# A hybrid attention layer on 8 cores: tile 0's squares from natural rows, rotary keys copied out of PSUM, idle products at the start, another order of loads and DVE steps

## The chip, the cores and the metric

The kernel runs on 8 cores of one Trainium2 chip, four on each of two dies. Each core makes the output of 128 of the 1,024 tokens; the cores exchange nothing. The time is the device time of the slowest core in microseconds (us).

## What is computed

One layer of a streaming encoder, for `x` of 1 x 1024 x 2048 in float32. The input is normed and projected; three groups of heads mix the frames (a sliding window with sinks, a latent attention with rotary keys, a cross attention to 256 memory tokens); gated, they go through `w_o` and are added to `x`.

```python
def hybrid_layer(x, mem, positions, g_in, w_in, ...):
    h = rms_norm(x, g_in)
    (a_q, a_k, a_v, a_gate, b_cq, b_ckv, b_kr, b_gate, m_q, m_gate) = jnp.split(h @ w_in, points, axis=-1)
    qa, ka = rope(rms_norm(a_q, a_g_q), positions), rope(rms_norm(a_k, a_g_k), positions)
    out_a = swa_sink_attention(qa, ka, a_v, a_sinks) * jax.nn.silu(a_gate)
    qb = rms_norm(b_cq, b_g_cq) @ b_w_q_up             # 4 heads: 128 columns + 64 rotary ones
    kvb = rms_norm(b_ckv, b_g_ckv) @ b_w_kv_up         # 4 heads: keys 128, values 128
    kb_rope = rope(rms_norm(b_kr, b_g_k_rope), positions)   # the rotary keys, one head for all
    out_b = mla_attention(...) * jax.nn.silu(b_gate)
    out_m = memory_cross_attention(qm, km, vm) * jax.nn.silu(m_gate)
    return x + jnp.concatenate([out_a, out_b, out_m], -1) @ w_o
```

## The kernel before

All large products are made in three parts. ScalarE (ACT) copies an operand to a rounded high part (`high`, `x_high`, `kvr_high`), VectorE (DVE) subtracts it from the raw one and leaves the low part (`low`, `x_low`, `kvr_low`), and TensorE (PE) multiplies high by high, low by high and high by low (`three`, lines 1462 to 1466). Every instruction stream is written out by hand: SP issues the loads, GpSimd (POOL) makes the roots and gains, and each engine takes its steps in program order, waiting on semaphores.

Tiles: each core goes over all 8 tiles of 128 tokens, t = 0 to 7, its own first, for the latent keys and values. A tile of `x`, transposed, comes in two halves x(t,0) and x(t,1) of 512 KB each, into 3 buffers. A tile is 16 steps of three products with `w_kvr` (256 latent and 64 rotary columns) into one PSUM bank. ACT's `latent_out(t)` copies the latent out of the bank and squares it; POOL's `latent_root` makes the roots; PE turns the latent (`turn_latent`), multiplies it up (`up`, 12 products of 512 columns), and DVE norms the keys (`key_sum`, `key_norm`), which PE turns in the next but one tile (`turn_keys`). Between these steps stand the weight pieces of the other projections, 119 pieces of 512 KB: `EARLY[t]` in the middle of tile t, `LATE[t]` behind it, piece 39 (`XEND`) and all later ones after the last tile. Pieces 39 to 57 are of the B gate (bg), the memory keys (mk) and so on. SP loads the pieces into 6 buffers (`w_raw`), later into more.

What the change touches:

- The mean square of each token, from the untransposed ("natural") rows: `load_natural(t, h)` brings half a tile to `xn`, ACT's `natural_square` (line 713) squares and sums it, POOL's `token_mean` adds the halves. For tile 0 no natural rows are loaded: ACT's `own_square` (line 720) squares the transposed tile, PE's `own_sums` (line 1757) sums over partitions by 8 products with a vector of ones in front of each half of tile 0, and `own_sums_out` (line 724) copies the sums.
- The low parts of x(0,0) and x(0,1) lie in the `w_raw` buffers 0 and 1, which therefore take weights only when tile 0 is through. SP (line 527 on) issues, for t = 1, the load of x(2,1), which waits until the first half of tile 1 has been used; then it waits for tile 0 and issues pieces 0 to 3; then natural(1,0), x(3,0), natural(1,1), pieces 4 and 5; for t = 2, x(3,1) and so on.
- The rotary keys: ACT squares them out of PSUM (line 738), and DVE's `kr_norm(t)` (line 1181) reads them again from the PSUM bank, so the bank is free when `kr_normed` has counted it. For t >= 3 PE waits for the norm of tile t - 2 before it begins (line 1766).
- DVE's order. For tile t: `low` of `EARLY[t]`, `latent_low(t-1)`, `x_low(t+1,0)`, `low` of `LATE[t]`, `key_keep(t-2)`, `x_low(t+1,1)`, `key_sum`, `kr_norm`, `key_norm` of t - 1, and at the end of t = 1, 2 and 3 the three parts of `angles` (the angles for the rotary tables, six operations in the middle part). After the tiles: line 1388 on.
- The gains (`rows`, 1,072 floats copied to all partitions): 96 of them in the first loads, the rest at t = 3.

Of the kernel before, what the change touches and what calls it, by code (L numbers as in the profile page):

```python
# [81 lines left out]
def piece_slots():  # L82
# [19 lines left out]
XEND = 39  # L102

# [61 lines left out]
def layer(nc, io):  # L165
    with ExitStack() as ctx:
# [20 lines left out]
        def inside(start, size):  # L187
# [16 lines left out]
        invf, g_kr, g_aq, g_ak, g_cq, g_mq, g_qr, g_mk, sinks = (  # L204
# [267 lines left out]
        def _(sp):  # L472
# [98 lines left out]
        def _(pool):  # L571
# [75 lines left out]
            pool.wait_ge(own_squared, 2)  # L647
# [1272 lines left out]
```

## Time and profile before

| | us |
|---|---|
| median of 3 runs | 365.58 (365.25 to 401.25) |
| profiled execution | 364.34 |
| span of its slowest core (core 4) | 362.2 |
| spans of the 8 cores | 357.1 to 362.2 |
| TensorE busy | 332.9 (92%) |
| VectorE / ScalarE / GpSimd busy | 263.3 / 240.5 / 71.1 |
| loaded and stored | 89.64 MB, 247 GB/s on average |

Sizes of the loads, as the page has them: `own_raw` (the transposed own tile) 2 x 512 KB, `kvr_raw` 4 x 640 KB, a half of `x_raw`, `xn` or `mem_raw` and a piece of weights 512 KB each (0.524 MB), `up_raw` 1,024 KB, `rows` 48 KB and 488 KB, `masks` 72 KB, `posi` 4.5 KB.

The profile is of one execution, on its slowest core. A row of the timeline gives the start and duration of an instruction, or of several merged ones, and in brackets how long its engine had been idle and what ended that. Products overlap: the spacing of their starts, not their duration, is what one costs. The granted clock is a share of 2.4 GHz.

### The profile page before, as it was taken

To read this page: it belongs to the slowest core of one execution; us is meant where nothing else is said; L and a number is where in the kernel's file an instruction comes from. 1 tells how busy PE (TensorE), PEld (TensorE's weight loads), DVE (VectorE), ACT (ScalarE), POOL (GpSimd) and SP (SyncE) were. 2 spreads that over 40 slices of the span, in tenths; PEclk is the share of its full clock that TensorE was granted. 3 is DMA by queue.
4 is the path that set the end of the run, shared out by engine and by line. 5 is a ranking of instruction groups with operands and counts; after the bars stand their busy time and mean duration, and the time that the engine had idled before them with its cause. 6 is when DMAs were issued, how large, how long until landed. Compare 5 with 4: busy or idle time off the path is not lost.

```text
span 362.2 us, 5948 instructions; the slowest of 8 cores (357.1 to 362.2 us)
## 1 busy us (share of the span) xinstructions
PE 332.9 (92%) x1762; PEld 276.5 (76%) x1762; DVE 263.3 (73%) x374; ACT 240.5 (66%) x390; POOL 71.1 (20%) x92
## 2 busy tenths in 40 slices
PE   0999968999999999998688999999999989999995
PEld 0999847988899978886567548668888768878884
DVE  0755867778673396785799797497666679989992
ACT  3865664777682597657988496363575786868770
POOL 0055131625341133534162100010000000000000
PEclk9999996999999999999999999999999999999999
DMA  6966997989946778799987755265354999999961
GB/s 177 330 206 196 315 311 275 300 301 276 314 172 214 241 262 250 228 284 316 327 296 258 233 152 153 82 230 202 116 178 149 290 311 339 342 340 328 314 237 52
DMA packets 25103, 89.64 MB, mean 247 GB/s; under 512 B 3312, under 2 KB 3440, under 8 KB 24816
## 3 DMA queue, kind: packets, MB, share of 16 engines
q1 hardware_dynamic: 24928, 89.24, 75.9%
q8 instruction: 15, 0.25, 0.3%
q14 instruction: 16, 0.13, 0.2%
q10 hardware_dynamic: 144, 0.02, 0.1%
HBM read 88.20 MB, written 1.05 MB: 246 GB/s over the span
## 4 chain that ended last, share of the span: by engine, by line
PE 72%; DMA 8%; DVE 7%; ACT 6%; issue 5%; POOL 1%; ACTq 0%; DVEq 0%; POOLq 0%; SPq 0%
PE ps L1464 20%; PE ps L1466 19%; PE ps L1465 19%; DMA x_raw<-in_xT 4%; PE ps L1636 2%; PE ps L1635 2%; DMA w_raw<-in_w 2%; PE ps L1661 2%; DMA own_raw<-in_xoT 2%; ACT w_hi L693 1%; PE ps L1760 1%; DVE w_lo L1055 1%; PE ps L1652 1%; DVE mem_lo L1061 1%; DVE spare_lo L1055 1%
## 5 line engine op out<-in xcount | busy, mean ns | idle before, releaser
L1055 DVE TENSOR_TENSOR w_lo<-w_raw,w_hi 128x1024 fp32r<-128x1024 f32 x70 | 83.4, 1227 | 18.9 <-ACT w_hi L693 18.4
L693 ACT ACTIVATE w_hi<-w_raw 128x1024 fp32r<-128x1024 f32 x70 | 71.1, 1054 | 17.6 <-DMA w_raw<-in_w 14.5
L1464 PE MATMUL ps<-w_hi,win_hi 128*128 128x512 f32 (+1 forms) x160 | 60.9, 380 | 6.7 <-DVE w_lo L1055 5.6
L1465 PE MATMUL ps<-w_hi,win_lo 128*128 128x512 f32 (+1 forms) x160 | 59.0, 369 | 0.0
L594 POOL TENSOR_TENSOR rr<-ss,mhalf 128x1 f32<-128x1 f32 (+5 forms) x35 | 34.7, 995 | 81.7 <-DVE ss L1110 35.9
L1466 PE MATMUL ps<-w_lo,win_hi 128*128 128x512 f32 (+1 forms) x134 | 48.8, 365 | 0.0
L1464 PE MATMUL ps<-kvr_hi,x_hi 128*128 128x320 f32 x128 | 42.8, 335 | 5.3 <-DVE kr_all L1183 5.3
L1464 PEld LDWEIGHTS ps<-w_hi,win_hi 128*128 128x128 f32 x160 | 30.2, 189 | 14.9 <-issue 10.5
L1466 PE MATMUL ps<-kvr_lo,x_hi 128*128 128x320 f32 x128 | 41.2, 322 | 0.0
L1465 PE MATMUL ps<-kvr_hi,x_lo 128*128 128x320 f32 x112 | 35.5, 317 | 0.0
L1465 PEld LDWEIGHTS ps<-w_hi,win_lo 128*128 128x128 f32 x160 | 30.2, 189 | 4.3
L1464 PEld LDWEIGHTS ps<-kvr_hi,x_hi 128*128 128x128 f32 x128 | 25.8, 201 | 6.3 <-issue 5.9
L1061 DVE TENSOR_TENSOR x_lo<-x_raw,x_hi 128x1024 fp32r<-128x1024 f32 x14 | 17.2, 1229 | 17.5 <-ACT x_hi L706 17.5
L1466 PEld LDWEIGHTS ps<-w_lo,win_hi 128*128 128x128 f32 x134 | 25.3, 189 | 4.1
L1464 PE MATMUL ps<-w_hi,mem_hi 128*128 128x512 f32 x64 | 26.2, 409 | 0.2 <-issue 0.2
L1466 PEld LDWEIGHTS ps<-kvr_lo,x_hi 128*128 128x128 f32 x128 | 25.6, 200 | 0.0
L1464 PE MATMUL ps<-w_hi,mixT_hi 128*128 128x512 f32 x64 | 25.1, 392 | 0.5 <-DVE spare_lo L1055 0.5
L1465 PE MATMUL ps<-w_hi,mem_lo 128*128 128x512 f32 x64 | 25.0, 391 | 0.0
L1465 PE MATMUL ps<-w_hi,mixT_lo 128*128 128x512 f32 x64 | 24.9, 389 | 0.0
L1055 DVE TENSOR_TENSOR spare_lo<-spare_raw,w_hi 128x1024 fp32r<-128x1024 f32 x16 | 19.3, 1220 | 5.4 <-ACT w_hi L693 5.0
L1465 PEld LDWEIGHTS ps<-kvr_hi,x_lo 128*128 128x128 f32 x112 | 21.9, 196 | 0.3
L706 ACT ACTIVATE x_hi<-x_raw 128x1024 fp32r<-128x1024 f32 x14 | 14.7, 1053 | 10.1 <-DMA x_raw<-in_xT 8.2
(271 smaller groups left out, 692.9 us busy)
## 6 DMA issues: line engine op xcount, KB each, us to landing
w_raw<-in_w SPq DMA_DIRECT2D x80, 512.0 KB, 6.1
spare_raw<-in_w SPq DMA_DIRECT2D x22, 512.0 KB, 6.8
more_raw<-in_w SPq DMA_DIRECT2D x17, 512.0 KB, 12.0
x_raw<-in_xT SPq DMA_DIRECT2D x14, 512.0 KB, 6.0
xn<-in_x_rows SPq DMA_DIRECT2D x14, 512.0 KB, 7.2
kvr_raw<-in_w_kvr SPq DMA_DIRECT2D x4, 640.0 KB, 10.9
mem_raw<-in_memT SPq DMA_DIRECT2D x4, 512.0 KB, 9.3
xn<-in_mem_rows SPq DMA_DIRECT2D x4, 512.0 KB, 5.4
```

Source lines behind the costliest of these rows:

```text
L594: return g.tensor_tensor(rr[s, a:b], ss[s, a:b], mhalf[s].to_broadcast([mhalf[s].shape[0], b - a]), ALU.pow)
L693: ins = a.activation(w_hi[:, n % SPLIT, :], piece_raw(n), ACT.Copy)
L706: a.activation(hi_of(unit), raw_of(unit), ACT.Copy).then_inc(x_hi_ready, 1)
L1055: ins = v.tensor_tensor(piece_lo(n), piece_raw(n), w_hi[:, n % SPLIT, :].bitcast(F32), ALU.subtract)
L1061: v.tensor_tensor(lo_of(unit), raw_of(unit), hi_of(unit).bitcast(F32), ALU.subtract).then_inc(x_lo_ready, 1)
L1464: mm(out, a_hi, b_hi, start=start, stop=False)
L1465: mm(out, a_lo, b_hi, start=False, stop=False)
L1466: return mm(out, a_hi, b_lo, start=False, stop=stop)
L1635: mm(ps[:, 4 + half, :], qT[:, h, :], knT[:, h, keys], start=True, stop=False)
L1636: ins = mm(ps[:, 4 + half, :], qrT[0:BR, h, :], krT[0:BR, keys], start=False, stop=True)
L1652: ins = turn(ps[:, 6 + k // 4, k % 4 * P:(k % 4 + 1) * P], b_p[:, h % 2, k * P:(k + 1) * P], ident[:])
L1661: ins = mm(ps[:, 3, h * BV:(h + 1) * BV], b_pT[:, k, :], vB[:, k, h * BV:(h + 1) * BV], start=(k == 0), stop=(k == TT - 1))
```

## The change

1. Natural rows of tile 0 are loaded and squared as those of other tiles, in tile 1's loop on ACT; `own_square`, `own_sums` and `own_sums_out` are gone, and with them POOL's wait for the squares.
2. The low parts of tile 0 lie in `w_raw` buffers 4 and 5. SP issues pieces 0 to 3 at the start of t = 1, ahead of x(2,1) and without a wait; pieces 4 and 5 come as before.
3. All of `rows` is loaded in the first loads; the order inside it is another.
4. ACT copies the rotary keys out of PSUM (`c_kept` now counts two for each tile) and squares the copy; DVE norms the copy; PE's waits for a free bank are on `c_kept`.
5. 14 products of the identity with itself stand ahead of TensorE's first tile (`WARM`).
6. DVE: the middle part of `angles` moves from the end of t = 2 to t = 3, behind `latent_low(2)`; the scaling of the sinks to t = 3. `q_norm(1)` moves behind the low part of piece 39, `latent_low(7)` ahead of the memory half at piece 41, `key_sum(7)` ahead of the one at piece 45, `key_norm(7)` from piece 47 to 46, `aq_sum` from 42 to 46, the first `aq_norm` from 49 to 50. POOL takes the roots of the last keys and the memory queries ahead of the window queries'. Two semaphores shared by memory queries and keys become four.

```diff
+WARM = 14
 def lo_of(unit):
     if kind == "x" and t == 0:
-        return w_lo[:, h, :].rearrange("p (k s) -> p k s", k=KT // 2)
+        return w_lo[:, RAW - 2 + h, :].rearrange("p (k s) -> p k s", k=KT // 2)
 # SP
     sp.dma_start(up_raw[:], io["w_kv_up"]).then_inc(up_loaded, 16)
-    sp.dma_start(rows[:, 0:SOON_ROWS], io["rows"][:, 0:SOON_ROWS].to_broadcast([P, SOON_ROWS])
-                 ).then_inc(rows_loaded, 16)
+    load_natural(0, 0)
     load_x(2, 0)
+    load_natural(0, 1)
+    sp.dma_start(rows[:], io["rows"].to_broadcast([P, rows.shape[-1]])).then_inc(rows_loaded, 16)
     sp.dma_start(posi[:], io["positions"]).then_inc(consts_loaded, 16)
     sp.dma_start(masks[:], io["masks"]).then_inc(consts_loaded, 16)
     for t in range(1, TT):
+        if t == 1:
+            for n in range(RAW - 2):
+                load_w(n)
         if t + 1 < TT:
             load_x(t + 1, 1)
-        if t == 1:
-            sp.wait_ge(x_used, 2)
-            for n in range(4):
-                load_w(n)
...
-        for n in range(4, RAW) if t == 1 else range(*LATE[t]):
+        if t == 1:
+            sp.wait_ge(x_used, 2)
+        for n in range(RAW - 2, RAW) if t == 1 else range(*LATE[t]):
             load_w(n if t == 1 else n + RAW)
-        if t == 3:
-            sp.dma_start(rows[:, SOON_ROWS:], io["rows"][:, SOON_ROWS:].to_broadcast([P, rows.shape[-1] - SOON_ROWS])
-                         ).then_inc(rows_loaded, 16)
 # POOL
-    pool.wait_ge(own_squared, 2)
     latent_root(TT - 1)
-    root(S_AQ, S_AQ + AH, aq_ms, 1, aq_root)
     key_root(TT - 1)
-    root(S_MQ, S_MQ + MH, mqk_ms, 1, mq_root)
+    root(S_MQ, S_MQ + MH, mq_ms, 1, mq_root)
+    root(S_AQ, S_AQ + AH, aq_ms, 1, aq_root)
 # ACT
     def latent_out(t):
         a.activation(c_nat[:, t % 2, :], ps[:, X_BANK(t), 0:BKVR], ACT.Copy).then_inc(c_kept, 1)
-        a.activation(kr_all[:, t, :], ps[:, X_BANK(t), BKVR:BKVR + BR], ACT.Square, scale=BR ** -0.5,
+        a.activation(kr_all[:, t, :], ps[:, X_BANK(t), BKVR:BKVR + BR], ACT.Copy).then_inc(c_kept, 1)
+        act.wait_ge(c_kept, 2 * t + 2)
+        a.activation(junk[:, 0:BR], kr_all[:, t, :], ACT.Square, scale=BR ** -0.5,
                      accum_out=ss[:, S_KR + t:S_KR + t + 1]).then_inc(kr_squared, 1)
-        act.wait_ge(c_kept, t + 1)
+        act.wait_ge(kr_squared, t + 1)
         a.activation(junk[:], c_nat[:, t % 2, :], ACT.Square, scale=BKVR ** -0.5,
     x_high(("x", 0, 0))
-    own_square(0)
...
     x_high(("x", 0, 1))
-    own_square(1)
-        if t >= 3:
+        if t >= 1 and t != 2:
             natural_square(t - 1, 0)
             natural_square(t - 1, 1)
 # DVE
     def kr_norm(t):
-        v.scalar_tensor_tensor(out=kr_all[:, t, :], in0=ps[:, X_BANK(t), BKVR:BKVR + BR],
+        v.scalar_tensor_tensor(out=kr_all[:, t, :], in0=kr_all[:, t, :],
         latent_low(t - 1)
+        if t == 3:
+            angles(1)
...
-        if t == 7:
-            q_norm(1)
-        if 1 <= t <= 3:
+        if t in (1, 3):
             angles(t - 1)
     for n in range(XEND, NPIECE):
         low(n)
+        if n == XEND:
+            q_norm(1)
+        if n == T_KEYS + 2:
+            latent_low(TT - 1)
+        if n == T_UP + SOON:
+            key_sum(TT - 1)
+        if n == T_UP + SOON + 1:
+            key_norm(TT - 1)
         if n in T_MEM:
             x_low(UNITS[T_MEM.index(n) - 4])
-        if n == T_KEYS + 2:
-            latent_low(TT - 1)
-        if n == XEND + 3:
+        if n == XEND + 7:
             aq_sum()
-        if n == T_UP + SOON:
-            key_sum(TT - 1)
-        if n == T_UP + SOON + 2:
-            key_norm(TT - 1)
-        if n in (T_AQ - 7, T_AQ - 3):
+        if n in (T_AQ - 6, T_AQ - 3):
             aq_norm(n == T_AQ - 3)
 # PE
     pe.wait_ge(pool_consts, 3)
+    for i in range(WARM):
+        mm(ps[:, 5, 0:P], ident[:], ident[:], start=True, stop=True)
     for t in range(TT):
         if t >= 3:
-            pe.wait_ge(kr_normed, t - 1)
+            pe.wait_ge(c_kept, 2 * (t - 1))
         for k in range(KT):
-            if t == 0 and k % 8 == 0:
-                own_sums(k // 8)
```

## Rows read from the trace of the kernel before

**Rows 1.** The page: busy time (share) and instructions of each engine.
```profile
PE 332.9 (92%) x1762; PEld 276.5 (76%) x1762; DVE 263.3 (73%) x374; ACT 240.5 (66%) x390; POOL 71.1 (20%) x92
```

**Rows 2.** Windows: length, busy us (instructions) by engine, granted clock, DMA share, GB/s.
```profile
0.00:20.00 20.00, 10.81 (x57) 10.84 (x58) 9.57 (x18) 12.99 (x23) 0.75 (x8) 1.00 0.84 256
25.00:30.00 5.00, 5.00 (x36) 4.80 (x35) 4.24 (x5) 3.96 (x5) 4.50 (x5) 1.00 0.02 5
30.00:33.50 3.50, 3.50 (x19) 3.05 (x19) 0.98 (x1) 0.99 (x5) 2.77 (x5) 1.00 0.98 270
30.00:52.20 22.20, 20.25 (x109) 17.25 (x108) 14.41 (x20) 13.07 (x25) 6.96 (x13) 1.00 0.98 304
55.00:60.00 5.00, 3.91 (x15) 3.90 (x16) 3.25 (x10) 2.41 (x3) 1.04 (x1) 0.50 1.00 340
60.00:80.00 20.00, 20.00 (x110) 18.07 (x109) 15.42 (x21) 13.85 (x22) 8.72 (x9) 0.97 0.81 271
```

**Rows 3.** Timeline of SP: the issue of x(2,1).
```profile
27.40 0.33 SPq L477 DMA_DIRECT2D x_raw<-in_xT  x1
```

**Rows 4.** Timeline of TensorE: products with ones, tile 3's start, piece 10.
```profile
9.19 3.54 PE L1760 MATMUL ps<-ones,xn 128*128 128x2 f32 x16 [9.19 <-ACT xn L721]
...
56.09 0.61 PE L1464 MATMUL ps<-kvr_hi,x_hi 128*128 128x320 f32 x1 [5.32 <-DVE kr_all L1183]
...
81.57 0.47 PE L1464 MATMUL ps<-w_hi,win_hi 128*128 128x512 f32 x1 [0.57 <-DVE w_lo L1055]
```

**Rows 5.** Timeline of ACT: high parts of x(2,1) and x(3,1); up_out(3)'s first step.
```profile
33.63 1.06 ACT L706 ACTIVATE x_hi<-x_raw 128x1024 fp32r<-128x1024 f32 x1 [1.53 <-DMA x_raw<-in_xT]
...
52.34 1.06 ACT L706 ACTIVATE x_hi<-x_raw 128x1024 fp32r<-128x1024 f32 x1 [3.31 <-DMA x_raw<-in_xT]
...
92.76 0.60 ACT L754 ACTIVATE k_nat<-ps 128x512 f32<-128x512 f32 x1 [0.81 <-PE ps L1466]
```

**Rows 6.** Timeline of DVE: x_low(2,1), key_keep(0), x_low(3,1), angles(1), low(4-6), low(10-12).
```profile
34.80 1.23 DVE L1061 TENSOR_TENSOR x_lo<-x_raw,x_hi 128x1024 fp32r<-128x1024 f32 x1 [3.81 <-ACT x_hi L706]
...
49.28 0.74 DVE L1122 TENSOR_SCALAR knT<-ps,cols 128x512 f32<-128x512 f32 x1
53.50 1.22 DVE L1061 TENSOR_TENSOR x_lo<-x_raw,x_hi 128x1024 fp32r<-128x1024 f32 x1 [3.48 <-ACT x_hi L706]
...
57.56 0.30 DVE L1086 TENSOR_SCALAR cq_junk<-cq 128x288 f32<-128x288 f32 x1
...
60.56 3.50 DVE L1055 TENSOR_TENSOR w_lo<-w_raw,w_hi 128x1024 fp32r<-128x1024 f32 x3 [0.17 <-DVE sin L1087]
...
80.20 3.49 DVE L1055 TENSOR_TENSOR w_lo<-w_raw,w_hi 128x1024 fp32r<-128x1024 f32 x3
```

**Rows 7.** Timeline of DVE: memory half, latent_low(7), aq_sum, low(48), end of first maximum.
```profile
174.96 1.22 DVE L1061 TENSOR_TENSOR mem_lo<-mem_raw,mem_hi 128x1024 fp32r<-128x1024 f32 x1 [1.87 <-ACT mem_hi L706]
176.10 0.41 DVE L1100 TENSOR_TENSOR cT_lo<-ps,cT_hi 128x256 fp32r<-128x256 f32 x1
...
180.69 1.21 DVE L1169 TENSOR_REDUCE ss<-a_sq 128x16 f32<-128x1024 f32 x1
...
194.46 1.22 DVE L1055 TENSOR_TENSOR w_lo<-w_raw,w_hi 128x1024 fp32r<-128x1024 f32 x1
...
206.90 0.15 DVE L1228 TENSOR_SCALAR st<-st 128x1 f32<-128x1 f32 x1
```

**Rows 8.** Timeline of TensorE: turn_keys(7), the first scores, the first turned probabilities.
```profile
193.40 0.63 PE L1483 MATMUL ps<-ident,k_nat 128*128 128x128 f32 x4 [1.07 <-DVE k_nat L1114]
...
198.86 1.02 PE L1635 MATMUL ps<-knT,qT 128*128 128x512 f32 x2
...
211.28 1.06 PE L1652 MATMUL ps<-ident,b_p 128*128 128x128 f32 x8 [0.73 <-ACT b_p L914]
```

**Rows 9.** Timeline of ACT: turned memory queries, table load for the first exponential.
```profile
206.54 0.60 ACT L891 ACTIVATE mqT<-ps 128x512 f32<-128x512 f32 x1 [3.28 <-PE ps L1612]
...
208.38 1.28 ACT L914 ACT_TABLE_LOAD   x1
```

More of the change, by code:

```diff
@@ L138 @@
 KM_BANKS = (6, 7)
-ROWS = (("invf", 32), ("b_g_k_rope", BR), ("a_g_q", AD), ("a_g_k", AD), ("b_g_cq", BQR), ("m_g_q", MD),
-        ("b_g_q_rope", BR), ("m_g_k", MD), ("sinks", AH))
-SOON_ROWS = 32 + BR
+ROWS = (("a_g_q", AD), ("a_g_k", AD), ("b_g_cq", BQR), ("m_g_q", MD), ("invf", 32),
+        ("b_g_q_rope", BR), ("b_g_k_rope", BR), ("m_g_k", MD), ("sinks", AH))
 def wait(e, sem, value):
@@ L203, in layer @@
         ends = np.cumsum([n for _, n in ROWS])
-        invf, g_kr, g_aq, g_ak, g_cq, g_mq, g_qr, g_mk, sinks = (
+        g_aq, g_ak, g_cq, g_mq, invf, g_qr, g_kr, g_mk, sinks = (
             rows[:, int(e) - n:int(e)] for e, (_, n) in zip(ends, ROWS))
@@ L675, in _ @@
                 token_root(MEM0 + t)
-            root(S_KM, S_KM + 2 * MH, mqk_ms, 2, km_root)
+            root(S_KM, S_KM + 2 * MH, km_ms, 1, km_root)
         @block.scalar
@@ L715, in natural_square @@
                 u = NAT[(i, h)]
[L716 removed]
+                act.wait_ge(xn_loaded[u % XN], 16 * (u // XN + 1))
                 a.activation(xn[:, u % XN, :], xn[:, u % XN, :], ACT.Square, scale=D ** -0.5,
                              accum_out=sx[:, 2 * i + h:2 * i + h + 1]).then_inc(xn_summed, 1)
[L720 to L727 removed]
             def col(kind, t=0):
@@ L886, in mq_out @@
                 act.wait_ge(acc_free["mq"], 1)
-                a.activation(mqT[:].rearrange("p h s -> p (h s)"), mq[:], ACT.Square, scale=MD ** -0.5).then_inc(mqk_squared, 1)
+                a.activation(mqT[:].rearrange("p h s -> p (h s)"), mq[:], ACT.Square, scale=MD ** -0.5).then_inc(mq_squared, 1)
             def mqT_keep():
@@ L1347, in _ @@
                     x_low(("x", t + 1, 0))
+                if t == 3:
+                    dve.wait_ge(rows_loaded, 16)
+                    do(v.tensor_scalar(sinks_s[:], sinks, 1.0 / SCALE_A, None, ALU.mult))
                 if t == 6:
@@ L1378, in _ @@
                 if t == 4:
-                    dve.wait_ge(rows_loaded, 32)
-                    do(v.tensor_scalar(sinks_s[:], sinks, 1.0 / SCALE_A, None, ALU.mult))
-                if t == 4:
                     cq_norm()
-                if t == 7:
-                    q_norm(1)
-                if 1 <= t <= 3:
+                if t in (1, 3):
                     angles(t - 1)
@@ L1755, in turn_mixed @@
                 ins.then_inc(mix_turned, 1)
-            def own_sums(h):
-                pe.wait_ge(own_squared, h + 1)
-                for k in range(KT // 2):
-                    ins = mm(ps[:, 7, 2 * h:2 * h + 2], xn[:, h, k * P:(k + 1) * P], ones[:], start=(k == 0),
-                             stop=(k == KT // 2 - 1))
-                ins.then_inc(own_summed, 1)
             pe.wait_ge(pool_consts, 3)
+            for i in range(WARM):
+                mm(ps[:, 5, 0:P], ident[:], ident[:], start=True, stop=True)
             for t in range(TT):
                 if t >= 3:
-                    pe.wait_ge(kr_normed, t - 1)
+                    pe.wait_ge(c_kept, 2 * (t - 1))
                 for k in range(KT):
-                    if t == 0 and k % 8 == 0:
-                        own_sums(k // 8)
                     if k % 8 == 0:
@@ L1885 @@
                                 f(b_g_k_nope).T, f(b_g_ckv)[0].reshape(2, P).T], 1),
-        "rows": np.concatenate([(10000.0 ** (-np.arange(0, AD, 2, dtype=np.float64) / AD)).astype(np.float32)[None],
-                                f(b_g_k_rope), f(a_g_q), f(a_g_k), f(b_g_cq), f(m_g_q), f(b_g_q_rope), f(m_g_k),
+        "rows": np.concatenate([f(a_g_q), f(a_g_k), f(b_g_cq), f(m_g_q),
+                                (10000.0 ** (-np.arange(0, AD, 2, dtype=np.float64) / AD)).astype(np.float32)[None],
+                                f(b_g_q_rope), f(b_g_k_rope), f(m_g_k),
                                 f(a_sinks)[0].reshape(AKV, AJ).T.reshape(1, AH)], 1),
```

43 lines of the change are left out of this document (14 added, 29 removed).

## The prediction

> **What bounds the kernel now.** I read the page first. TensorE works 332.9 of 362.2 us [rows 1], so only about 29 us can be won by order, and a part counts only where TensorE waits or where something makes it wait. Next I read the windows of the slowest core for such places. Two lie where the change acts: the front (to about 82 us) and the passage from the last tiles to the memory pieces (165 to 211 us).
>
> In the front, look at DMA. It moves 256 GB/s on average over the first 20 us, then 5 GB/s from 25 to 30 us, then 304 GB/s from 30 to 52.2 [rows 2]. The hole is SP's: its next issue, x(2,1), waits until tile 1 has used a buffer and comes at 27.40 [rows 3]; weights w0 to w3, 2.1 MB, stand behind it in SP's program. Who pays is seen at 56.09: TensorE stood 5.32 us for the rotary norm of tile 1 [rows 4], and the granted clock of 55 to 60 us is 0.50, the 1.2 GHz level [rows 2]. The chain of waits leads further back. The norm is DVE's, queued behind x_low(3,1), and that followed ACT's x_high(3,1), which began at 52.34 after 3.31 us of waiting for DMA [rows 5, 6].
>
> The wait that ends last is, however, not that of 56.09. From 53.50 DVE does x_low(3,1), the keys of tile 1, then six operations for the angles (57.56 to 60.56) and only then low(4) to low(6) [rows 6]. low(4) ends near 61.8. Had TensorE started tile 3 at 50.8, it would have been through its first half by 54.7 and have stood before piece 4 until 61.8. At 81.57 it waits for DVE again, 0.57 us, for low(10), which started at 80.20 [rows 4, 6]. So the front is DVE's queue, hung up on the landing of an x half. That is what I compute.
>
> **The change, part by part: the front.**
>
> *The queue of loads.* DMA no longer stops at 25 us, but more stands ahead of x(2,1). In the new order, in MB: own 1.05, kvr 2.62, x(1,0) and x(1,1) 1.05, up 1.05, natural(0,0) 0.52, x(2,0) 0.52, natural(0,1) 0.52, all rows 0.55, positions and masks 0.08, w0 to w3 2.10, and x(2,1) itself 0.52: 10.59 (sizes from the table above). The first 20 us move 20 x 0.256 = 5.12 [rows 2]. The rest, 5.47, at 0.304 MB/us takes 18.0 us: 38.0 us, if landing kept to the order.
>
> It doesn't. x(2,1) of before was first in an empty queue (0.52 MB), and landed, at about 33.5, when 3.5 x 0.270 = 0.95 MB had been moved: 0.42 more. x(3,1) was eleventh (5.77 MB) and landed, at about 52.2, when 22.2 x 0.304 = 6.75 had: 0.98 more [rows 2, 5]. With the one the new landing is 39.4, with the other 41.2. I take the middle, 40.3: the new queue is as deep as that of x(3,1), but its stream runs on without a start.
>
> The Trainium skill, in "DMA: Bandwidth & Descriptors", section "Queues, rings and completion order", says that each DMA engine takes its descriptors in ring order, but that completion isn't first in, first out per issuing engine. By ring order alone the sum below would be 2.3 us shorter; the two landings show the surplus, so the rows decide.
>
> Before, ACT began x_high(2,1) at 33.63 [rows 5]. Now it is 40.4. Its low part was there at 36.0, in time for TensorE; now it comes at 42.8, and TensorE stands 5 to 7 us inside tile 2 instead of the 5.32 before tile 3, and again comes back at half clock. The 24 products of this half take 24 x 0.26 = 6.2 us at that pace (15 products in 3.91 us of work in 55 to 60) instead of 24 x 0.14 = 3.4 (36 products in 25 to 30) [rows 2]; with up(1) behind them TensorE is at piece 0 near 52. low(0), in DVE's order, is ready at about the same time, so half clock costs nothing more here.
>
> *DVE's chain from there.* Call A the start of x_high(2,1). x_low(2,1) started at A + 1.17 (34.80), and key_keep(0) ended at A + 16.4 (50.02) [rows 5, 6]; the orders in between are the same in both kernels. Then x_low(3,1) had to wait until 53.50. Now x(3,1), six loads of 0.52 behind x(2,1), at 13.73 MB, lands by 20 + (13.73 + 0.98 - 5.12)/0.304 = 51.5, before A + 16.4 = 56.8: this wait of 3.48 is gone. From the start of x_low(3,1) to that of the angles it is 57.56 - 53.50 = 4.06; the angles (60.56 - 57.56 = 3.00) no longer lie in front. So low(4) starts at A + 20.5 = 60.9, against 60.56.
>
> From low(4) to low(10) it was 80.20 - 60.56 = 19.64 us. Now angles(1) (3.00) and the scaling of the sinks (one small operation, 0.2) lie in between. DVE is idle for 20 - 15.42 = 4.6 us in 60 to 80 [rows 2], about 1 of it behind POOL's root. So they cost between nothing, if they fill idle time, and 3.2, if none; as 3.5 is left to fill, I take 0.2. low(10) starts at A + 40.3 = 80.7 instead of 80.20: the front loses 0.5 us. With landings of 39.4 and 41.2 it wins 0.4 or loses 1.4; with none of the angles hidden, 3.0 more.
>
> *What this wait covers.* The products with ones (the first 16 took 3.54 us [rows 4], the others follow the same squares) and ACT's two squares go. TensorE gets through tile 0 earlier, by 3.5 us at most, but it then stands for x(2,1), so I count nothing; were x(2,1) in time, this would count. Of the 14 idle products, four of the shape took 0.63 us [rows 8], so they end by about 6 us even at half clock, some 5 us before the first real product; after a pause of 5.32 us the clock was at 0.50 [rows 2, 4]. I count nothing for them, nor a loss, as nothing is queued behind them so early. The natural rows of tile 0 cost ACT two squares in tile 1's loop, queued before latent_out(1): at 7.34 MB the second lands near 29, so they end near 31, and POOL's mean of tile 0 with them, some 5 us later than now. Who needs it is key_sum(0), behind x_low(2,1), not before 42.7. Without that cover it would cost up to 5.
>
> *Rotary keys out of PSUM.* ACT gets one more copy of 64 columns per tile and two waits on its own results. Behind it stand x_high(t+1,1) and up_out(t-1); before up_out ACT sat idle 0.81 us for TensorE [rows 5]. The copy lies in that idle time and costs nothing; were it more than 0.81, each tile would pay the excess. In return TensorE no longer waits for the norm at tile 3; what that is worth is in DVE's chain already.
>
> **The passage to the memory pieces.** Here DVE is nearly full, and TensorE waited for it at 193.40 (1.07 us, for the keys of tile 7) and, through ACT, at 211.28 (0.73) [rows 8]. The new order puts latent_low(7) (0.41) ahead of the memory half for which DVE idled 1.87 us; aq_sum (1.21), a memory half (1.22) and one piece's low (1.2) go behind the key norm [rows 7]. So turn_keys(7) comes up to 4 us sooner. That alone isn't the gain: low(48) comes after the same work as before and ends at 195.69 - 0.4 = 195.3. Piece 48 has six products of 512 columns, 1.4 us at 512/320 of the spacing above; TensorE begins the attention scores behind it at 196.8 instead of 198.86, 2.1 us earlier, and with them the turned memory queries, for which ACT sat 3.28 us before 206.54 [rows 8, 9]. Next late is DVE's first maximum: it ended at 207.05 and now ends at 206.7, as DVE's work is only shortened by the 0.4. ACT, no longer held by TensorE, starts the table load for the exponential then, at 206.75 instead of 208.38 [rows 7, 9]: 1.6 us. All that follows waits on TensorE, and I let it keep them. Bounds: nothing, if ACT's queue stays where it is, and 2.1, the lead of TensorE. aq_norm goes one piece later, ahead of a use six pieces on: nothing. The last queries' rotation behind low(39) may win TensorE some 1 us at piece 39, but piece 41 waits for DMA: nothing.
>
> **Sum.** Profiled execution 364.34 us (its span of 362.2 and 2.1 around it), front + 0.5, passage - 1.6: 363.2, or 1.1 less. The median of the runs shown, 365.58, is 1.24 above the profiled one; from it the same difference gives **364.5 us**.
>
> **The rivals.**
> - *The landing isn't late.* If DMA served x(2,1) at 36, as if w0 to w3 hardly stood ahead, A + 40.3 = 76.4: the front wins 3.8, with the passage 5.4: 360.2 us. For it speaks the empty stretch of 25 to 30 us, against it the landings in order. Chance 0.15.
> - *The other side: x(2,1) lands later still.* Each us of delay costs one, since ACT and DVE are held by it in order; beyond A = 41.5 the kernel is slower than before. If the rows of 0.55 MB, read by all partitions from the same bytes, and 8 cores without a pause bring DMA to 0.270 MB/us, the rate of 30 to 33.5 us [rows 2], the landing is 20 + (5.47 + 0.7)/0.270 = 42.9, A = 43.0: 2.6 more than forecast, 367.1 us. Chance 0.20.
> - *The passage gives nothing*, as DVE's queue takes back what the order gives: 366.1 us. Chance 0.15.
> - *Half clock through pieces 0 to 3.* If TensorE, working between waits from 42 to 57 us, stayed at the 1.2 GHz level, as in 55 to 60 now [rows 2], up(1) and four pieces, 2.7 + 5.5 us at 0.23 per product, would take twice as long: 372.7. Against it: over 60 to 80 the level was back (0.97) after one such stretch. The Trainium skill describes the like in "TensorE: Matmul & The Clock Gate", section "HAM oscillation — how this bites in real kernels": stretches of products parted by DMA waits each start cold. Chance 0.04.
>
> **How the numbers follow.** The forecast with its own bounds (363 to 366) has 0.46, the rivals 0.15, 0.20, 0.15 and 0.04. The range takes in the early landing (360.2) and the late one with part of the angles uncovered: 360 to 368. Two per cent, 7.3 us, is about what a measurement of this kernel can tell from no change. Faster than 358.3 needs the early landing and tile 0's gain as well: 0.05. Slower than 372.9 needs half clock, or a late landing with the angles uncovered: 0.05. Within 2%: 0.90.
>
> **What would show it.** Right: no hole of DMA at 25 to 30 us; x_high(2,1) waiting for DMA and starting near 40; a TensorE wait of 5 us or more inside tile 2 and none at tile 3's start; low(10) near 80.7; turn_keys(7) 108 to 110 us behind piece 10 (it was 111.8), the first turned probabilities 128.1 behind it (129.7). Wrong: x_high(2,1) starting before 37 or after 42; TensorE waiting in tiles 4 to 7 for a copy of ACT; the first exponential no sooner behind low(10).

## The result, and the profile after

The changed kernel takes 370.36 us (368.78 to 371.71), against 366.95 (365.25 to 401.25) of the kernel before run beside it: a ratio of 1.0125, 95% interval 1.0085 to 1.0164. Forecast were 364.5 us and a range of 360 to 368: by the interval the kernel became 3 to 6 us slower where I expected it 1 us faster. The profiled execution took 370.46 us, its slowest core (core 4 again) has a span of 368.6 against 362.2.

The page of the changed kernel, span and busy time [rows 1]:

```profile
span 368.6 us, 5954 instructions; the slowest of 8 cores (362.0 to 368.6 us)
## 1 busy us (share of the span) xinstructions
PE 335.5 (91%) x1758; PEld 278.3 (76%) x1758; DVE 265.3 (72%) x374; ACT 243.6 (66%) x399; POOL 74.4 (20%) x92
```

TensorE is busy 2.6 us longer than before. The windows of the same core, columns as in [rows 2]:

```profile
25.00:30.00 5.00, 3.93 (x28) 3.69 (x27) 4.67 (x3) 4.22 (x6) 1.61 (x1) 1.00 0.95 287
...
40.00:45.00 5.00, 1.06 (x4) 1.09 (x5) 2.24 (x4) 3.59 (x5) 0.12 (x1) 0.75 0.98 313
45.00:50.00 5.00, 5.00 (x23) 4.96 (x22) 3.39 (x8) 5.00 (x7) 0.91 (x1) 0.56 0.46 177
50.00:55.00 5.00, 5.00 (x25) 4.21 (x24) 5.00 (x6) 4.82 (x13) 2.29 (x1) 1.00 0.28 91
...
60.00:65.00 5.00, 3.03 (x20) 2.75 (x19) 3.57 (x6) 3.78 (x5) 1.15 (x2) 1.00 0.83 265
...
85.00:90.00 5.00, 3.51 (x9) 2.81 (x10) 5.00 (x6) 4.70 (x9) 0.51 (x1) 0.69 0.21 80
```

The hole of DMA at 25 to 30 us is filled (287 GB/s instead of 5), but a new one has opened at 45 to 55 us (177 and 91). SP issues x(3,1) and then nothing for 13 us:

```profile
38.14 0.33 SPq L476 DMA_DIRECT2D x_raw<-in_xT  x1
51.53 0.33 SPq L502 DMA_DIRECT2D xn<-in_x_rows  x1
```

natural(2,0) needs a buffer that ACT frees by squaring natural(1,0), from 50.31 on and so behind the late x_high(2,1). ACT's timeline has the landing [rows 5]:

```profile
41.41 1.06 ACT L703 ACTIVATE x_hi<-x_raw 128x1024 fp32r<-128x1024 f32 x1 [8.18 <-DMA x_raw<-in_xT]
```

ACT waits 8.18 us for x(2,1); A, the start of x_high(2,1), is 41.41 instead of 33.63. TensorE's timeline [rows 4, 8], first the second half of tile 2, then pieces 4 and 10 and the first turned probabilities:

```profile
43.94 0.60 PE L1450 MATMUL ps<-kvr_hi,x_hi 128*128 128x320 f32 x1 [5.88 <-DVE x_lo L1047]
...
64.50 0.47 PE L1450 MATMUL ps<-w_hi,win_hi 128*128 128x512 f32 x1 [1.97 <-DVE w_lo L1041]
...
86.49 0.47 PE L1450 MATMUL ps<-w_hi,win_hi 128*128 128x512 f32 x1 [3.14 <-DVE w_lo L1041]
...
217.45 1.06 PE L1636 MATMUL ps<-ident,b_p 128*128 128x128 f32 x8 [1.06 <-ACT b_p L900]
```

The wait of 5.32 before tile 3 is gone, one of 5.88 stands inside tile 2, as forecast, and two that I did not expect stand behind it. Piece 10 starts 4.92 us later than before, the first turned probabilities 6.17, the end 6.4. DVE's timeline [rows 6]: x_low(2,1), key_keep(0), x_low(3,1), key_sum(1), low(4), the last step of angles(1), low(10):

```profile
42.57 1.23 DVE L1047 TENSOR_TENSOR x_lo<-x_raw,x_hi 128x1024 fp32r<-128x1024 f32 x1 [11.02 <-ACT x_hi L703]
...
57.06 0.74 DVE L1108 TENSOR_SCALAR knT<-ps,cols 128x512 f32<-128x512 f32 x1
57.72 1.21 DVE L1047 TENSOR_TENSOR x_lo<-x_raw,x_hi 128x1024 fp32r<-128x1024 f32 x1
60.21 0.69 DVE L1095 TENSOR_REDUCE ss<-k_nat 128x4 f32<-128x512 f32 x1 [1.28 <-POOL floor_c L638]
...
63.14 3.48 DVE L1041 TENSOR_TENSOR w_lo<-w_raw,w_hi 128x1024 fp32r<-128x1024 f32 x3
...
69.24 2.01 DVE L1073 TENSOR_TENSOR sin<-sin,cq_junk 128x288 f32<-128x288 f32 x1
...
85.12 3.49 DVE L1041 TENSOR_TENSOR w_lo<-w_raw,w_hi 128x1024 fp32r<-128x1024 f32 x3
```

DVE no longer waits for x(3,1). It now waits 1.28 us for POOL before key_sum(1), and low(10) starts at 85.12 instead of 80.20.

The slowest core isn't the typical one. Here and below "core means" are means over the cores of a profiled execution, each core's start read from its own timeline. In many executions some cores had a lower granted clock, near 0.90 on average; such executions are left out of the ratios and such cores of all core means and mean spans, and "counted" are the others.

| core mean, us | A | low(4) | low(10) | turned probabilities | span |
|---|---|---|---|---|---|
| before | 31.75 | 57.70 | 77.74 | 209.18 | 360.18 |
| after | 40.33 | 62.06 | 83.94 | 214.36 | 365.41 |

From the turned probabilities to the end it is 151.0 us in both. The whole loss (5.2) is there by low(10) (6.2); 1.0 comes back behind it.

### The profile page after: what moved, and what is told of

It is laid out like the page before. It is cut to its first block, busy times and chain, and to the rows that moved or that the text cites. A ratio compares the mean times of both kernels' runs of the same rounds, so it can differ in the third digit from the quotient of the medians.

```text
span 368.6 us, 5954 instructions; the slowest of 8 cores (362.0 to 368.6 us)
## 1 busy us (share of the span) xinstructions
PE 335.5 (91%) x1758; PEld 278.3 (76%) x1758; DVE 265.3 (72%) x374; ACT 243.6 (66%) x399; POOL 74.4 (20%) x92
## 4 chain that ended last, share of the span: by engine, by line
PE 61%; DMA 12%; DVE 11%; issue 5%; ACT 5%; POOL 3%; SPq 1%; DVEq 0%; ACTq 0%; POOLq 0%
PE ps L1450 17%; PE ps L1452 17%; PE ps L1451 17%; DMA x_raw<-in_xT 4%; DMA kvr_raw<-in_w_kvr 4%; DMA prev_raw<-in_xpT 3%; DMA w_raw<-in_w 2%; PE ps L1645 2%; DVE w_lo L1041 2%; PE ps L1620 2%; DVE w_lo L1037 2%; PE ps L1619 2%; DVE spare_lo L1041 1%; ACT w_hi L690 1%; POOL rr L592 1%
## 5 line engine op out<-in xcount | busy, mean ns | idle before, releaser
L592 POOL TENSOR_TENSOR rr<-ss,mhalf 128x1 f32<-128x1 f32 (+5 forms) x35 | 37.7, 1077 | 88.5 <-DVE ss L1096 51.6
L1452 PE MATMUL ps<-w_lo,win_hi 128*128 128x512 f32 (+1 forms) x134 | 49.6, 370 | 0.0
L1047 DVE TENSOR_TENSOR x_lo<-x_raw,x_hi 128x1024 fp32r<-128x1024 f32 x14 | 18.2, 1302 | 21.5 <-ACT x_hi L703 21.2
L714 ACT ACTIVATE xn<-xn 128x1024 f32<-128x1024 f32 x20 | 20.9, 1050 | 1.4 <-DMA xn<-in_x_rows 1.4
```

The costliest lines, as they stand in the source:

```text
L592: return g.tensor_tensor(rr[s, a:b], ss[s, a:b], mhalf[s].to_broadcast([mhalf[s].shape[0], b - a]), ALU.pow)
L714: a.activation(xn[:, u % XN, :], xn[:, u % XN, :], ACT.Square, scale=D ** -0.5, accum_out=sx[:, 2 * i + h:2 * i + h + 1]).then_inc(xn_summ ...
L1047: v.tensor_tensor(lo_of(unit), raw_of(unit), hi_of(unit).bitcast(F32), ALU.subtract).then_inc(x_lo_ready, 1)
L1452: return mm(out, a_hi, b_lo, start=False, stop=stop)
```

## The experiments

Theory 1: the loads placed ahead of x(2,1) hold ACT and DVE, both in order, and with them the front. Theory 2: the angles cost more in their new place. Theory 5: the passage gives what the prediction put on it. Rivals: POOL's roots, the rotary copy and the clock behind TensorE's pauses, or TensorE's own work. The natural rows of tile 0 were not tried alone.

The table gives the core means (of e3 six cores, of e14 four), and the mean span over the counted cores of all executions less the same of the kernel before on the same chip.

| kernel | A | low(4) | low(10) | span less before (cores) |
|---|---|---|---|---|
| e1 after, x(2,1) first | 32.62 | 55.33 | 77.69 | -1.1 (68) |
| e2 after, two pieces ahead | 37.32 | 59.05 | 80.58 | +0.7 (28) |
| e3 after, angles back | 40.60 | 65.33 | 86.91 | +7.7 (22) |
| e5 before, load order | 34.34 | 59.07 | 79.35 | +2.4 (56) |
| e6 before, rotary copy | 32.06 | 57.48 | 79.04 | +2.0 (86) |
| e7 after, no idle products | 40.77 | 62.50 | 84.36 | +4.9 (32) |
| e8 angles early | 32.94 | 55.12 | 75.19 | -3.6 (40) |
| e9 x(3,1) ahead too | 32.38 | 54.29 | 74.43 | -4.0 (32) |
| e11 after, old passage | 40.58 | 62.31 | 83.91 | +6.2 (26) |
| e12 after, angles in idle time | 40.95 | 61.51 | 82.64 | +2.9 (34) |
| e14 after, low(4) first | 39.76 | 58.19 | 82.81 | +5.4 (22) |

### The loads

e1, and e2 with only pieces 2 and 3 moved behind x(2,1):

```diff
+                if t + 1 < TT:
+                    load_x(t + 1, 1)
                 if t == 1:
                     for n in range(RAW - 2):
                         load_w(n)
-                if t + 1 < TT:
-                    load_x(t + 1, 1)
```

> The changed kernel, with the load of x(2,1) issued ahead of pieces 0 to 3 again; all else as changed. Theory 1 (the loads ahead of x(2,1) hold ACT and DVE, which are in order, and with them the front): the hole of DMA at 25 to 30 us is back, x_high(2,1) starts near 34 instead of 41.41, pieces 0 to 3 land by about 40, x(3,1) near 52 again, so that x_low(3,1) starts near 53.5 instead of 57.72 and low(10) near 80 instead of 85.12: about 365 us. Rival (the front is held by what else was moved into it: tile 0's natural squares, POOL's roots and the angles): low(10) stays behind 84 although x_high(2,1) is early: 369 us or more.

> The changed kernel, with only pieces 0 and 1 ahead of x(2,1), pieces 2 and 3 behind it. Theory 1, with the landing given by the megabytes ahead of it: 1.05 MB less at 0.304 MB per us is 3.4 us, so x_high(2,1) starts near 38.0 and low(10) near 81.7: about 367 us, between the changed kernel and the kernel of the run before. Rival (DMA shares itself among the loads in flight, so that what stands ahead decides little): x_high(2,1) stays near 41, low(10) near 85: 370 us.

e1 takes the loss back, all of it: 0.9963 of the kernel before (0.9904 to 1.0022); that it is faster than the kernel before isn't shown. On its slowest core:

```profile
34.54 1.06 ACT L703 ACTIVATE x_hi<-x_raw 128x1024 fp32r<-128x1024 f32 x1 [1.36 <-DMA x_raw<-in_xT]
```

low(10) comes 6.2 us sooner than in the changed kernel on the core means. The hole of DMA stays filled (308 GB/s over 20 to 40 us), against the expectation: tile 0's natural rows and the gains, 1.5 MB, last until x(2,1) is issued at 26.41. So the hole was never worth pieces 0 to 3, and low(0) isn't made before 43. In e2 A is 3.0 us sooner and low(10) 3.4: in this range a microsecond of landing is a microsecond of low(10). Theory 1 holds, its rivals fall.

e5, the same order put into the kernel before, whose queue is 1.54 MB shorter:

```diff
+                if t == 1:
+                    for n in range(RAW - 2):
+                        load_w(n)
                 if t + 1 < TT:
                     load_x(t + 1, 1)
-                if t == 1:
-                    sp.wait_ge(x_used, 2)
-                    for n in range(4):
-                        load_w(n)
```

> The kernel before, with only the new order of loads: pieces 0 to 3 ahead of x(2,1) without a wait, the low parts of tile 0 in the other two buffers; no natural rows of tile 0, the gains still in two parts. Theory 1: 1.54 MB less stand ahead of x(2,1) than in the changed kernel, 5.1 us less at 0.304 MB per us, so x_high(2,1) starts near 36.3 (33.63 before, 41.41 in the changed kernel). x(3,1) lands earlier too and is no longer waited for, so the 2.7 us are paid out of the 3.48 us that DVE idled before x_low(3,1): low(4) starts near 60, low(10) near 80, and the time is that of the kernel before within 1 us. Rival (any piece ahead of x(2,1) costs its transfer): low(10) near 83, 2.5 us slower.

A moves by 2.6 us, as expected (2.7), and still the kernel is slower: 1.006 (1.0024 to 1.0096), by about as much as the rival said. The 3.48 us that I meant to pay with are core 4's; over the eight cores DVE waited 1.84 us for x(3,1) on average. low(10) is 1.6 later on the core means, not the rival's 2.8. The rest lies behind it: all eight cores wait for aq (0.5 to 3.2 us near 101), as ACT waits for piece 19 to land; before it was five (0.8 to 1.7). That this landing is the cause is read, not tested.

### DVE's queue behind the landing

e3 puts `angles(1)` back at the end of tile 2:

```diff
-                    if t == 3:
-                        angles(1)
-                if t in (1, 3):
+                if 1 <= t <= 3:
                     angles(t - 1)
```

> The changed kernel, with the middle part of the angles back at the end of tile 2, ahead of low(4). Theory 2 (where it stands, this part costs more than its work: it runs beside POOL's gain of prev_raw and its last operation takes 2.01 us instead of 0.46): low(10) starts near 83.5 instead of 85.12, about 368.5 us. Rival (it is on DVE's chain in either place, and costs the same): low(4) starts near 66 instead of 63.1, low(10) stays near 85, 370 us.

Both were wrong: low(10) is 3.0 later, the mean span 2.6 us longer than that of the changed kernel. Theory 2 falls: the move was a gain, and of about the size that the prediction gave it (3.00 less ahead of low(4), 0.2 more behind): on the core means it is 3.3 and 0.3.

e12 leaves the loads and moves both parts into DVE's idle time ahead of x_low(2,1):

```diff
                     x_low(("x", t + 1, 0))
+                if t == 1:
+                    dve.wait_ge(rows_loaded, 16)
+                    angles(0)
+                    angles(1)
-                    if t == 3:
-                        angles(1)
-                if t in (1, 3):
+                if t == 3:
```

> The changed kernel, loads and all, with only the first two parts of the angles moved into the stretch in which DVE idles for x(2,1) (11.02 us there), ahead of x_low(2,1). Theory (the third mis-sized term: DVE's chain behind the landing is without slack, so every operation in it counts in full): x_high(2,1) stays near 40 to 41, x_low(3,1) comes 1.9 us sooner behind it, low(10) 5 to 6 us sooner, near 78 to 79 on the mean of the cores instead of 83.9; the kernel is 3 to 5 us faster than the changed one, about as fast as the kernel before, with x(2,1) as late as ever. Rival (the late landing holds TensorE itself, whatever DVE does): low(10) at most 2 us sooner, 369 us.

My theory fell here: some 4.9 us of work leave DVE's chain, and low(10) comes 1.3 sooner (1.9 with A put equal); 1.0117 of the kernel before (1.0076 to 1.0158). Between low(4) and low(10) DVE waited in the changed kernel for POOL alone (1.7 us on the core means); now it waits for ACT as well (2.1). DVE's timeline of its slowest core, with key_sum(1), low(7) to low(9) and x_low(4,1):

```profile
58.95 0.69 DVE L1095 TENSOR_REDUCE ss<-k_nat 128x4 f32<-128x512 f32 x1 [2.27 <-POOL floor_c L638]
...
68.67 5.20 DVE L1041 TENSOR_TENSOR w_lo<-w_raw,w_hi 128x1024 fp32r<-128x1024 f32 x3 [1.47 <-ACT w_hi L690]
...
75.89 1.23 DVE L1047 TENSOR_TENSOR x_lo<-x_raw,x_hi 128x1024 fp32r<-128x1024 f32 x1 [1.35 <-ACT x_hi L703]
```

Three others were close behind: POOL's roots, ACT's high part of a late piece, and x(4,1). e14 takes POOL's waits out of the way of low(4):

```diff
                     for n in range(*EARLY[t]):
                         low(n)
+                    if t == 3:
+                        key_sum(1)
+                        kr_norm(1)
+                        key_norm(1)
-                if t >= 1:
+                if t >= 1 and t != 2:
                     key_sum(t - 1)
```

> The changed kernel, with the key norms of tile 1 behind low(4) to low(6) on DVE instead of ahead of them. Theory (DVE's two waits for POOL ahead of low(4), 1.28 and 1.11 us, and the 2 us of work between them are what makes low(4) late): low(4) starts near 59, TensorE's wait of 1.97 us before piece 4 is gone and with it the half clock, low(10) 2 us sooner, 368 us. Rival (TensorE's own work behind the landing is as long): low(10) less than 1 us sooner, 370 us; or the keys of tile 1 then come late themselves, and TensorE waits at its turn of them.

Against the same four cores of the changed kernel low(4) comes 3.8 us sooner, low(10) 1.0, of which 0.5 is A. On its core 0 TensorE no longer waits at piece 4; it waits 1.10 at piece 7 and 3.50 at piece 10. The rival holds: the stretch from A to low(10) is DVE's own sum, with other chains 1 to 2 us behind, so no one of these edits buys back the late landing.

### The rotary copy and the idle products

e6, the copy alone in the kernel before:

```diff
-                a.activation(kr_all[:, t, :], ps[:, X_BANK(t), BKVR:BKVR + BR], ACT.Square, ...)
+                a.activation(kr_all[:, t, :], ps[:, X_BANK(t), BKVR:BKVR + BR], ACT.Copy).then_inc(c_kept, 1)
+                a.activation(junk[:, 0:BR], kr_all[:, t, :], ACT.Square, ...)
...
-                    pe.wait_ge(kr_normed, t - 1)
+                    pe.wait_ge(c_kept, 2 * (t - 1))
```

> The kernel before, with only the copy of the rotary keys out of PSUM by ScalarE, the norm from the copy, and TensorE's waits on the copy. Theory (the wait for the norm of tile 1 is not the last one to end): TensorE starts tile 3 near 51 instead of 56.09, but stands as long before piece 4, whose low part DVE has at 61.8; low(10) within 0.5 us of 80.2, the time within 1 us of the kernel before. Rival (the 5.32 us before tile 3 were on the path): 2 us or more faster. Other rival (the copy lengthens latent_out by 0.47 us in each of eight tiles and ScalarE delays x_high and up_out): 1 to 4 us slower.

Slower, 1.004 (1.0017 to 1.0064), by a way that neither theory named. TensorE on its slowest core, and two of its windows:

```profile
60.34 0.77 PE L1466 MATMUL ps<-w_hi,win_hi 128*128 128x512 f32 x1 [6.84 <-DVE w_lo L1057]
```

```profile
55.00:60.00 5.00, 0.00 (x0) 0.00 (x0) 3.94 (x8) 2.75 (x4) 0.25 (x1) 0.76 0.98 317
60.00:65.00 5.00, 4.67 (x12) 3.74 (x13) 5.00 (x6) 4.44 (x7) 1.70 (x1) 0.55 0.68 256
```

TensorE does half of tile 3 early and then stops once, longer, before piece 4. Before, it stopped at tile 3 [rows 4], and the products at the 1.2 GHz level ran while DVE was still at low(4). Now that level (0.55) falls on pieces 4 and 5 (60.34 to 64.3), and the waits of DVE for ACT behind them grow: low(4) to low(10) takes 21.57 instead of 20.04, with 3.5 us of them instead of 2.4. That the slow products are the cause is read from these rows, not tested.

In the changed kernel with the copy undone (e13, e17) only six cores count, numbers 6 and 7 in three executions; they have 363.5 where the same two have 365.4 with the copy. That is too few; what the copy does behind a late landing stays open.

> The changed kernel, with the rotary copy undone: DVE norms the rotary keys out of PSUM, and TensorE waits for the norm of tile 1 before tile 3. Theory (the copy by itself made the kernel before 1.5 us slower, since it moved TensorE's pause and the half clock behind it from tile 3 to piece 4): from low(4) to low(10) about 20.4 us instead of 21.9, and the time 1 us below the changed kernel. Rival (with x(2,1) late, TensorE has no time to lose before tile 3: the norm ends at 61.4, 24 products of tile 3 at full pace then take until 64.9, and piece 4 started at 64.50): no sooner, 0 to 3 us slower than the changed kernel.

> The changed kernel, with the rotary copy undone. TensorE then pauses for the norm before tile 3 (some 3 us) and no longer before piece 4. Theory (as in the kernel before, the copy moves the pause to where its half clock costs): 1 us below the changed kernel, 369.4. Rival (with x(2,1) late the products of tile 3 are themselves late, so that the freedom to make them early is worth what the pause costs): the changed kernel's time within 0.7 us, or up to 3 us above it.

e7 sets `WARM = 0`:

> The changed kernel without the 14 idle products. Theory: they buy nothing, as TensorE pauses 5.9 us after them and its first products run at half pace in any case: tile 0 ends where it did (near 22.5) and the time is that of the changed kernel within 0.5 us. Rival (they bring the full level earlier): tile 0 slower by up to 3 us, which would be hidden by the landing of x(2,1) all the same.

1.0132 (1.0086 to 1.0178) of the kernel before, mean span 365.3 with and without them: nothing, as expected.

### The passage

e4 and e16 are the same kernel, that of before with the new order behind the last tile; e11 is the changed one with the old:

```diff
+                if n == XEND:
+                    q_norm(1)
+                if n == T_KEYS + 2:
+                    latent_low(TT - 1)
...
-                if n == T_UP + SOON + 2:
+                if n == T_UP + SOON + 1:
                     key_norm(TT - 1)
```

> The kernel before, with only the new orders behind the last tile (DVE's q_norm(1), latent_low(7), key_sum(7), key_norm(7), aq_sum and first aq_norm, and POOL's order of roots). Theory 5 (this part gives what the prediction put on it): the first turned probabilities come 127.8 to 128.1 us behind piece 10 instead of 129.7, 1.6 to 1.9 us less than the kernel before. Rival (the shorter passage of the changed kernel comes from its later start, which lets loads run ahead): no change, 129.7 behind piece 10.

> The kernel before, with only the new orders behind the last tile. Theory 5: on the mean of the cores, from low(10) to the first turned probabilities 130.0 us instead of 131.4 in the kernel before, the time 1 to 2 us less, about 0.996 of it. Rival (what the order gives there depends on the later start of the changed kernel): no change.

> The changed kernel, with the orders behind the last tile as in the kernel before (DVE's q_norm(1), latent_low(7), key_sum(7), key_norm(7), aq_sum and first aq_norm, POOL's roots). Theory 5 (this part gives what the prediction put on it, in whatever front): from low(10) to the first turned probabilities 1.0 to 1.6 us longer, the time 1 to 1.6 us above the changed kernel, 372. Rival: no change.

Alone it gives the kernel before 2.3 and 2.7 us of mean span (14 counted cores each; for a ratio there were too few executions). From low(10) to the turned probabilities e16 takes 129.4 on its four counted cores, where the same four took 131.8 before. Undone in the changed kernel, that stretch grows from 130.4 to 131.6 and the mean span by 0.8 (from executions on two chips). Theory 5 holds, with 1 to 2.5 us.

### Faster than both

e8 takes e1's order, loads only 96 gains, the positions and the masks early, and fills DVE's wait for x(2,1) with the first two parts of the angles; e9 also issues x(3,1) ahead of pieces 4 and 5:

```diff
+            sp.dma_start(rows[:, 0:SOON_ROWS], ...).then_inc(rows_loaded, 16)
+            sp.dma_start(posi[:], ...); sp.dma_start(masks[:], ...)
             load_natural(0, 0)
...
+                if t == 1:
+                    dve.wait_ge(rows_loaded, 16)
+                    angles(0)
+                    angles(1)
...
+                if t == 2:
+                    for n in range(RAW - 2, RAW):
+                        load_w(n)
```

> The changed kernel with x(2,1) ahead of pieces 0 to 3, only 96 of the gains in the first loads with positions and masks right behind them (the rest at t = 3), and the first two parts of the angles put where DVE idles 4.7 us for x(2,1), the third part at t = 3. Theory (with x(2,1) early the front is bound by DVE's own work, some 6.3 us of which now lie in an idle stretch): x_high(2,1) near 33.5, TensorE's waits before piece 4 (2.77 in the kernel with x(2,1) first) and piece 10 (1.80) fall to 1.5 and 0, low(10) near 74, and the time 4 to 6 us below the kernel before. Rival (other loads, or POOL's roots, take the place of DVE's work): low(10) near 78, the time as with x(2,1) first, 1 us below the kernel before.

> The kernel with the angles early, with x(3,1) issued ahead of pieces 4 and 5 (1.05 MB, 3.3 us at 0.32 MB per us). Theory (the next late thing is the landing of x(3,1), for which ScalarE waited 2.36 us there and DVE 4.19): x_high(3,1) starts near 50.5 instead of 52.68, low(4) near 56 instead of 57.9, and the time is 1 to 2 us below the kernel with the angles early. Rival (pieces 4 and 5 then come late instead, or the landing of piece 19 near 96 sets the pace): no change.

Both are faster than the kernel before: e8 takes 361.72 us, 0.991 (0.9874 to 0.9946), e9 360.67, 0.9893 (0.9816 to 0.9969). That e9 gains on e8 isn't shown (4.0 and 3.6 less, on different chips). low(10) is 2.5 sooner in e8 than in e1, not 5: ACT waited for x(3,1) until 52.68 on the slowest core. With that moved (e9) TensorE's waits there are:

```profile
56.11 0.47 PE L1459 MATMUL ps<-w_hi,win_hi 128*128 128x512 f32 x1 [2.20 <-DVE w_lo L1049]
...
97.65 0.36 PE L1459 MATMUL ps<-w_hi,win_hi 128*128 128x256 f32 x1 [1.63 <-ACT aq L772]
```

Neither e15 (e9 with e14's edit; mean span 355.6, e9 355.9) nor e10 (e9 with the rotary copy undone; 357.2) is faster than e9. In e10 the rival held: on one chip with e9 it is 1.3 us longer, so the copy that cost 2.0 in e6 gains here, though low(10) starts at 74.4 in both. Why isn't shown.

> The fastest kernel so far (x(2,1) first, angles early, x(3,1) ahead of pieces 4 and 5), with the key norms of tile 1 behind low(4) to low(6). Theory: TensorE's wait of 2.20 us before piece 4 falls under 0.5, low(10) 1 to 2 us sooner (74.4 on the mean of the cores there), the time 1 to 2 us less, near 359. Rival (landings of weights, as of piece 19, set the pace from there): no change, 360.7 us.

> The kernel of the run before this one in the list, with the copy of the rotary keys undone: DVE norms out of PSUM again, and TensorE waits for the norm of tile 1 before tile 3. Theory (where DVE's queue sets the time, TensorE's freedom to start tile 3 early only moves its pause from the start of tile 3 to piece 4, where the half clock after it falls on work that is late): as fast as with the copy, or up to 1.5 us faster. Rival (the copy gives TensorE time): 1 us or more slower.

## Why the prediction was wrong

On core 4 the forecast was 1.1 us less, and 6.4 more came. Of the difference of 7.5, 7.2 lie in four terms of the sum, the rest behind them.

1. *The landing* (forecast A = 40.4): 41.41 on this core, 1.0 late; the core mean is 40.33. The way from queue to landing was right, within its bounds on the mean. The Trainium skill ("DMA: Bandwidth & Descriptors", "Queues, rings and completion order") says that loads don't complete first in, first out. The trace has a small case: the 4.5 KB of positions landed at 29.76, the gains issued ahead of them at 32.37. But that isn't what made x(2,1) later than its place in the queue gave (38.0): on all eight cores it landed behind every load issued ahead of it and ahead of every one issued behind it (on core 4 at 41.27, between 39.60 and 43.29). What the prediction had as a surplus is there: by 41.27 DMA had moved 11.7 MB (283 GB/s), 1.1 more than the 10.59 of its place.
2. *low(4) at A + 20.5*: A + 21.73 on every core, 1.2 too short. Up to x_low(3,1) it held to 0.1 (57.72, A + 16.31). Then key_sum(1) waited 1.28 for POOL. I had named POOL late and hidden for tile 0, and not asked the same of tile 1. In the kernel before, core 4 hid this wait behind x(3,1); cores 2 and 5 already had the 1.28.
3. *low(4) to low(10)* (19.84): 21.98, 2.1 too short. This is the step that failed most in its reasoning, an overlap taken for granted: "as 3.5 is left to fill, I take 0.2". Of DVE's idle time only the waits for ACT could be filled. On the core means they were 2.4 us before and are gone, while those for POOL stayed (1.6 and 1.7). And the angles took 4.2 us there, not 3.0, as on six cores one of their steps stood some 2 us beside POOL's gain. Nor does the stretch fall back when the angles leave it: e3 has 21.58, now with 3.1 us of waits for ACT, and the copy alone gave the kernel before 21.57 (e6). So a second chain, of TensorE and ACT, had grown to about the length of DVE's; how much of that is the copy's in the changed kernel stays open.
4. *The passage* (-1.6): on core 4 low(10) to the turned probabilities grew by 1.25 (132.33 against 131.08), 2.85 worse; on the core means it fell by 1.0. The order gives what was forecast or more (e16); but TensorE came out of a pause of 3.14 before piece 10, and 85 to 90 us ran at 0.69. The cores bear this out: the four with such a stretch (0, 4, 5 and 7, granted clock 0.66 to 0.72) took 131.5 for the passage, the four without (1.00) 129.3. Of that price the prediction said "half clock costs nothing more here", of the landing's pause alone; that a second pause would follow it did not see.

Beside these terms stands one omission: I added up from A, on a core whose own A (33.63) and wait for x(3,1) (3.48) were the largest of the eight. On the core means A moved by 8.6 us, not 6.8, and A to low(4) gave back 4.2, not 6.4. The forecast low(10), 80.7, was already 3.0 later than the core mean before (77.74), where I counted 0.5. So the front's loss, which the sum put at 0.5 and which is 6.2 on the means, was mis-sized twice: by the core it was counted on and by the waits and overlaps behind the landing. The rival "x(2,1) lands later still" had the mechanism, one microsecond for one, and the wrong point of balance: it put it at A = 41.5, while e2 is already no faster than the kernel before at a core mean of 37.3.

Right were: the filled hole, the wait inside tile 2 and none before tile 3, POOL's mean of tile 0 hidden, and the idle products worth nothing. Wrong in small was that the copy "costs nothing" (e6). Of the Trainium skill's rule on stretches parted by waits ("TensorE: Matmul & The Clock Gate", "HAM oscillation — how this bites in real kernels") I had made a rival with a chance of 0.04; its full form, half clock through pieces 0 to 3, did not come (1.00 in 50 to 55 us), but on core 4 a slow stretch followed the pauses of 5.88 and 3.14.

## What to carry to other kernels

A hole in DMA before a late issue is not free room: fill it with what is small enough to end when the critical load is issued, and count on every core, not on the slowest alone, how much later that load lands. Idle time of an in-order engine is room only for the waits whose cause stays where it is: ask of each wait what ends it. And a wait taken from TensorE early in a stretch can come back later if another engine sets the end, with the slow clock behind it (e6).

## What the hardware showed that I had not expected

POOL's small operations stretch beside a DVE that works without gaps. POOL's timeline of the changed kernel: the mean of tile 0 while DVE was idle, then that of tile 1 and the steps behind it while DVE made low(0) to low(3) and x_low:

```profile
31.67 0.30 POOL L609 TENSOR_SCALAR ss<-sx 128x1 f32<-128x1 f32 x1 [5.06 <-ACT xn L714]
...
52.67 2.29 POOL L609 TENSOR_SCALAR ss<-sx 128x1 f32<-128x1 f32 x1 [6.75 <-ACT xn L714]
55.12 0.97 POOL L627 TENSOR_SCALAR floor_x<-ss 128x1 f32<-128x1 f32 x1 [0.16 <-POOL ss L609]
...
59.87 0.24 POOL L638 TENSOR_SCALAR floor_c<-ss 128x1 f32<-128x1 f32 x1
69.03 1.91 POOL L588 TENSOR_TENSOR prev_raw<-prev_raw,cols 128x1024 f32<-128x1024 f32 x1 [6.61 <-DMA prev_raw<-in_xpT]
```

The same operation took 0.30 us and 2.29 (2.28 to 2.30 on all eight cores), and the roots of tile 1 7.4 us from first to last, against 4.0 on core 4 before, where DVE idled for x(3,1) meanwhile, and 5.1 on the mean of the cores. It goes the other way too: the step of the angles at 69.24 took 2.01 us beside POOL's gain, which had started at 69.03, its like before it 0.46. The Trainium skill ("SBUF — State Buffer", section "Who interferes with whom") says that DVE and GpSimd share one pair of ports, that whichever starts first holds it for its whole instruction, and that a DVE operation with two inputs in SBUF contends with GpSimd's reads. The trace agrees so far as the low parts and this step have two such inputs. On cores 1 and 2 the step that stood beside the gain has one (2.05 us instead of 0.31), so two inputs are not the whole of it.

TensorE's clock did not go by the length of a pause alone. Before piece 4 the cores of the changed kernel paused 1.69 to 2.23 us. Behind pauses of 2.18, 2.19, 2.20 and 2.23 (cores 6, 3, 2 and 1) 63 to 66 us (on core 3 66 to 69) ran at 0.50 to 0.56, near the 1.2 GHz level; behind 1.69, 1.97, 2.19 and 2.22 (cores 7, 4, 5 and 0) the clock stayed at 1.00. These last four are the ones that paused longest before piece 10 (3.11 to 3.73) and ran slow behind it.
